# Latent attention: where the products for the maxima stand, who negates the maximum, and when GpSimd's second addition runs

**Trace summary.** How to read it: one execution, slowest core, us unless ns; L and a number is a source line. 1 busy time by engine, 2 the same in 40 slices (tenths; PEclk the granted TensorE clock), 3 DMA queues, 4 the chain that set the end, 5 groups by cost and what they waited for, 6 DMA issues and landing times. The chain is left out here.

```text
span 2381.4 us, 42995 instructions
## 1 busy us (share of the span) xinstructions
PE 2280.1 (96%) x17607; PEld 2024.0 (85%) x17607; DVE 1421.0 (60%) x2180; ACT 803.7 (34%) x1398; POOL 336.4 (14%) x291
## 2 busy tenths in 40 slices
PE   6999999999999999999888889998999999999997
PEld 5887779999999889998655569877999999998886
DVE  5331266533554566765666646768676676667877
ACT  5321132213333223324333444324223223234444
POOL 0000000001110001112466531000121121120001
PEclk9999999999999999999999989999999999999999
DMA  6325623235442533214101128421232232259434
GB/s 278 120 84 184 228 104 116 91 135 202 167 161 96 188 116 107 71 48 164 34 19 64 39 85 327 158 89 68 74 109 91 73 109 91 73 174 274 126 104 124
DMA packets 126875, 295.56 MB, mean 124 GB/s; under 512 B 19808, under 2 KB 63280, under 8 KB 117376
## 3 DMA queue, kind: packets, MB, share of 16 engines
q1 hardware_dynamic: 98112, 238.67, 29.8%
q10 hardware_dynamic: 24640, 39.46, 4.5%
q0 software_dynamic: 3968, 15.21, 1.7%
HBM read 207.83 MB, written 85.53 MB: 123 GB/s over the span
## 5 line engine op out<-in xcount | busy, mean ns | idle before, releaser
L62 PE MATMUL ps<-prj_w,h_hi 128*128 128x512 f32 (+1 forms) x864 | 254.9, 379 | 4.1 <-DVE h_lo L755 4.1
L62 PE MATMUL ps<-h_hi,fill_whi 128*128 128x384 f32 x672 | 235.2, 350 | 4.9 <-ACT fill_st L1119 2.4
L62 PE MATMUL ps<-wt 128*128 128x320 f32 (+2 forms) x1046 | 227.2, 327 | 2.3 <-DVE merged L3315 1.3
L62 PE MATMUL ps<-h_lo,fill_whi 128*128 128x384 f32 x672 | 226.1, 336 | 2.7 <-issue 2.7
L62 PE MATMUL ps<-h_hi,fill_wlo 128*128 128x384 f32 x672 | 226.5, 337 | 0.0
L62 PE MATMUL ps<-ys,mergedr 128*128 128x256 f32 (+1 forms) x1056 | 219.2, 296 | 0.4 <-issue 0.4
L62 PE MATMUL ps<-zb,mergedr 128*128 128x320 f32 (+2 forms) x764 | 200.4, 327 | 4.9 <-issue 2.7
L62 PE MATMUL ps<-zb,wt 128*128 128x384 f32 (+3 forms) x758 | 200.2, 325 | 0.0
L62 PEld LDWEIGHTS ps<-prj_w,h_hi 128*128 128x128 f32 x864 | 158.0, 190 | 42.7 <-issue 10.6
L62 PEld LDWEIGHTS ps<-wt 128*128 128x128 f32 x1046 | 179.6, 189 | 16.7 <-issue 2.6
L62 PEld LDWEIGHTS ps<-ys,mergedr 128*128 128x128 f32 x1056 | 174.2, 190 | 0.7 <-issue 0.7
(11 more groups left out here) (509 smaller groups left out, 4723.1 us busy)
## 6 DMA issues: line engine op xcount, KB each, us to landing
wraw<-in_w_ffn_in SPq DMA_DIRECT2D x22, 1024.0 KB, 5.2
prj_raw<-in_w_ada SPq DMA_DIRECT2D x16, 1024.0 KB, 5.8
fill_raw<-in_w_fill SPq DMA_DIRECT2D x30, 512.0 KB, 4.6
wtf<-a_dram SPq DMA_DIRECT2D x55, 256.0 KB, 2.6
bg_dram<-fill_st ACTq DMA_DIRECT2D x72, 192.0 KB, 2.0
xf<-bg_dram POOLq DMA_DIRECT2D x24, 576.0 KB, 7.1
tok_dram<-prj_tst ACTq DMA_DIRECT2D x45, 256.0 KB, 2.0
prj_raw<-in_w_tok SPq DMA_DIRECT2D x10, 1024.0 KB, 7.0
```

The costliest lines, as they stand in the source:

```text
L62: mm = pe.matmul(out, lhs[a], rhs[b], start=first and n == 0, stop=last and n == 2, skip_group_check=onto)
```

**Old kernel.**

- runs: 2383.01, 2387.59, 2388.78 us; median 2387.59
- profiled execution: 2383.17 us, its span 2381.4 us
- mean granted TensorE clock: 0.990
- busy share of the span: PE 96%, DVE 60%, ACT 34%, POOL 14%
- tiles 0 to 7 of latent attention: 1156.4 to 1404 us of the span

**Computes.**

```python
keys = jnp.concatenate([_apply_rope(ak, cos, sin), cache['k'].astype(ak.dtype)], axis=1)
vals = jnp.concatenate([av, cache['v'].astype(av.dtype)], axis=1)
y_at = _block_attention(_apply_rope(aq, cos, sin), keys, vals)
...
s = jnp.einsum('bqkgd,bskd->bkgqs', qblk, k).astype(jnp.float32) * scale
p = jax.nn.softmax(s, axis=-1).astype(v.dtype)
return jnp.einsum('bkgqs,bskd->bqkgd', p, v)
```

**Modification.** It has five parts. (1) PE's order inside a tile: visits go in pairs, and the product for a head's maximum (`head(h)`) stands on both sides of a pair and on both sides of each block of values. (2) `shifts(i, 1)` moves from the end of tile i - 1 to the start of tile i, and `queries(i + 2, 0)` is made at the end of tile i instead of at the start of tile i + 1; ScalarE's copies and `turn` follow, and waits for `norm` move with them. (3) VectorE's reduction writes the maximum negated into `qpart`, and the multiplication by -1, the tile `mx` and the semaphore `nm` go. (4) `next_split` for key group 1 of tile i + 1 comes after the first maximum of tile i, that for group 0 of tile i + 2 after the seventh; `norm_b` comes after the second. (5) GpSimd's second addition of two of the three trios waits until the split named beside it is done (`part`). Ahead of tile 0, `queries(1, 0)` takes the place of `shifts(0, 1)`.

```diff
-        turn = lambda i, k: 4 * i + k + (1 if 4 * i + k >= 2 else 0)
+        def turn(i, k):
+
+            if i == 0:
+                return (0, 1, 3, 5)[k]
+            return 4 * i + (0, 2, 3, 5 if i < LAST else 4)[k]
...
-            def add_trio(n):
+            def add_trio(n, split=None):
...
                 gp.wait_ge(sem["paired"], 2 * n + 1)
+                if split is not None and split[0] <= LAST:
+                    gp.wait_ge(sem["part"], 2 * split[0] + split[1] + 1)
                 gp.tensor_tensor(c[:], c[:], b[:], ALU.add).then_inc(sem["paired"], 1)
...
-                    add_trio(3 * i - 1)
+                    add_trio(3 * i - 1, (i + 1, 1))
...
-                add_trio(3 * i + 1)
+                add_trio(3 * i + 1, (i + 2, 0))
...
+                if kv == 0 and i >= 3:
+                    pe.wait_ge(sem["norm"], i - 2)
                 turn_queries(pe, kv, PT).then_inc(sem["ptm"], 1)
...
-                pe.wait_ge(sem["nm"], AH * i + G * kv + G)
+                pe.wait_ge(sem["mx"], AH * i + G * kv + G)
                 pe.wait_ge(sem["pte"], turn(i, 2 + kv))
-                if kv == 1 and i >= 2:
+                if kv == 1 and i == LAST:
                     pe.wait_ge(sem["norm"], i - 1)
...
+                shifts(i, 1)
+                head(0)
+                step(0)
+                step(1)
+                head(1)
                 if more:
-                    shifts(i + 1, 1)
-                else:
-                    sums(LASTG)
+                    queries(i + 1, 1)
+                step(2)
+                step(3)
+                head(2)
+                if i:
+                    sums(3 * i - 1)
+                values(i, 0)
+                head(3)
+                step(4)
+                step(5)
+                head(4)
+                if more:
+                    shifts(i + 1, 0)
+                step(6)
+                head(5)
+                if i:
+                    spread_sums(i - 1)
+                values(i, 1)
+                sums(3 * i)
+                head(6)
+                step(7)
+                step(8)
+                head(7)
+                if i + 2 <= LAST:
+                    queries(i + 2, 0)
+                values(i, 2)
+                sums(3 * i + 1)
...
-            shifts(0, 1)
+            queries(1, 0)
             for i in range(LAST + 1):
                 tile(i)
+            sums(LASTG)
...
-                v.tensor_reduce(mx[:, a % 2:a % 2 + 1], ps[:, 0:3, 0:TH], AX.XY, ALU.max).then_inc(sem["mx"], 1)
-                v.wait_ge(sem["mx"], AH * i + h + 1)
-                v.tensor_scalar(qpart[kv][:, a, 0:1], mx[:, a % 2:a % 2 + 1], -1.0, None, ALU.mult).then_inc(sem["nm"], 1)
+                v.tensor_reduce(qpart[kv][:, a, 0:1], ps[:, 0:3, 0:TH], AX.XY, ALU.max, negate=True).then_inc(sem["mx"], 1)
...
-                if 0 <= i < NT - 3:
-                    norm_b(i + 3)
                 for h in range(AH):
                     if i < LAST:
                         shift(i + 1, h)
+                    if 0 <= i < LAST and h == 0:
+                        next_split(i + 1, 1)
+                    if 0 <= i < NT - 3 and h == 1:
+                        norm_b(i + 3)
...
-                if i + 2 <= LAST:
-                    next_split(i + 2, 0)
-                    next_split(i + 2, 1)
+                    if i + 2 <= LAST and h == 6:
+                        next_split(i + 2, 0)
```

More of the change, by code:

```diff
@@ L1920, in attention @@
         prc = g.hole
-        mx = ph.sb("mx", [P, 2])
         ones, spread = ph.sb("ones", [P, 32]), ph.sb("spread", [P, G, HD])
@@ L1928, in attention @@
         names = ("load qload const knd kpow kout ktm kte qd qpow rope cpart qtm qte csmm cmx cex cptm cpte comm cdone "
-                 "part s1 mx nm ptm pte s2 ex pv paired sums rc spread norm evict yout0 yout1 kv dve mly mlw mlhi b0y1 b0y2 b0w b0yh b0wh b0yl b0wl b0mm b0ev b0out0 b0out1 b0out2 b0out3 b0out4 b0out5 b1lo")
+                 "part s1 mx ptm pte s2 ex pv paired sums rc spread norm evict yout0 yout1 kv dve mly mlw mlhi b0y1 b0y2 b0w b0yh b0wh b0yl b0wl b0mm b0ev b0out0 b0out1 b0out2 b0out3 b0out4 b0out5 b1lo")
         sem = {n: ph.sem(n) for n in names.split()}
@@ L2208, in spread_sums @@
                 if i < LAST:
-                    pe.wait_ge(sem["pte"], turn(i + 2, 2) + 1 if i + 2 <= LAST else turn(LAST, 3) + 1)
+                    pe.wait_ge(sem["pte"], (turn(i + 2, 2) if i + 2 <= LAST else turn(LAST, 3)) + 1)
                 else:
@@ L2220, in tile, with step, head @@
                 more = i < LAST
-                for j in range(NT):
+                def step(j):
                     for kv in range(KV):
                         scores(i, kv, j)
[L2224 to L2241, removed]
-                if more:
-                    shifts(i + 1, 1)
-                else:
-                    sums(LASTG)
+                def head(h):
+                    if more:
+                        shift_scores(i + 1, h)
+                shifts(i, 1)
[3 more added lines that the diff above has]
+                head(1)
+                if more:
+                    queries(i + 1, 1)
[9 more added lines that the diff above has]
+                head(4)
+                if more:
+                    shifts(i + 1, 0)
[13 more added lines that the diff above has]
+                sums(3 * i + 1)
             queries(0, 0)
@@ L2351, in tile @@
                 more = i < LAST
+                shifts(i, 1)
                 for j in range(NT):
                     exponentials(i, j)
-                    if more and j < 2:
-                        queries(i + 1, j)
+                    if more and j == 1:
+                        queries(i + 1, 1)
                     if more and j == 5:
```

**Estimate beforehand.** PE's work plus its waits bound each tile, 31.3 us falling to 28.2. Tile 0's 0.4, five tiles of 3.1 and tile 6's 3.6 sum to 19.5; from 2383.17 that gives 2363.7, forecast 2364, range 2355 to 2377.

**Effect.** New time over old: 0.9932, so faster.

The changed kernel takes 2371.53 us in the median of 4 runs (2367.95 to 2372.55), the kernel before 2386.99 us; the ratio is 0.9932, 95% interval 0.9920 to 0.9944. A second set of runs gave 2368.72 us against 2387.33 (ratio 0.9921, 0.9908 to 0.9935). The forecast was 2364, range 2355 to 2377. The profiled execution took 2371.3 us, its span 2369.5.

What follows compares the result with a forecast made beforehand.

Steps and rivals of the forecast that it cites:

- four pair waits: In each tile, a pair's second visit waits for the first's exponential: 1.47 us visit to visit where 0.94 is work.
- one wait for a maximum: Between heads 4 and 5 of a tile PE still waits 0.39 us, the only head wait left.
- asking for the split at 3.85: PE needs the first split 3.85 us into a tile; the split is done by 3.4, margin 0.45.
- lower bound from recorded idle: Gain per tile counted from recorded idle: 3.6 us goes, some waits come, 2.3 less a tile.
- slip of 1.0: Start of tile 0: shifts wait for ScalarE's copy of queries(1, 0) in the same bank, some 1.0 us later.
- lost race that I had feared: Tile 0: norm_a's last step meets a GpSimd addition again, delaying one maximum, costing up to 0.9 us.
- anchor: Starting time of the forecast: the profiled execution's 2383.17 us, 4.4 below the median of three runs, 2387.59.
- Locks elsewhere: Rival, chance 0.20: norm_a's last step blocked by an addition, or first split late; 0.9 to 1.3 us in seven tiles, 2370 to 2373.
- Dear pairs: Rival, chance 0.08: both visits of a pair take 1.47 us, 2.1 back a tile, 2377 us.
- larger gain: Rival, chance 0.04: the pairs' wait and head 5's come out at half, 1.3 us more a tile, 2355.
- slower reduction: Rival, chance 0.06: negated reduction longer by x; a second pass, x = 1.36, gives 2385; x = 2 gives 2409.
- 5x - 3.5 a tile: Loss per tile if each reduction takes x us longer, after the slack between heads; 3.3 us at x = 1.36.

Runs made afterwards that it cites:

- reduce_twice: The changed kernel with every maximum of latent attention taken twice, the first into a tile nobody reads: 2413.15 us, ratio to before 1.0110.
- multiply_back: The changed kernel with the maximum written plainly and multiplied by -1 in a second instruction, as before: 2368.53 us, ratio to before 0.9922.
- filled: The changed kernel with other PE work (sums, query transposes, spread) between the two visits of each pair: 2355.10 us, ratio to before 0.9869.

**Why the prediction came out as it did.**

**The bound.** Right: PE's work and its waits set the tile. What a kernel's eight tiles lost or gained in its profile, its median lost or gained too, to within some 4 us; only `reduce_twice` moved by more, since the maxima ahead of tile 0 are doubled as well.

**The layout of a tile.** 28.2 forecast, 28.34 measured. The four pair waits (1.47 us from visit to visit, forecast from tile 7) are 1.38 to 1.46 in tile 3; the visit behind each takes 1.06 or 1.07 to the next start and not the 0.94 of the sum, so the four pairs are 9.86 us in place of 9.74, which is most of what the tile is over. The one wait for a maximum is where it was put. (The sum that has PE asking for the split at 3.85 comes to 3.87; measured is 4.00.) The lower bound from recorded idle (2.3 a tile) was too low; starts were the better measure.

**The split and the hold.** Right, and shown from both sides: the hold alone gives 8.4 us, its absence takes all. The two splits need it in the new order, one in the old.

**The negated reduction.** Right at no cost (1,358 ns). That it gains nothing holds for the medians, also by itself (ratio 0.9999), and not for tile 0: there it decides the race of `norm_a`, worth 0.75 us in the new order and 0.2 in the old. The Trainium skill's "Vector Engine (DVE) Microarchitecture Reference", section 2.3, has the negation as a mask set when the instruction is decoded; the trace agrees, 1,358 against 1,357 ns.

**Tile 0 and its start.** The slip of 1.0 was 1.1; tile 0 came out at 26.69, without the lost race that I had feared, so 0.7 won instead of 0.4. The race was won by 0.13 us, and `multiply_back` shows what won it: the multiplication that is gone ahead of that step, which the rival named as one of the points against itself, while the sum took it at nothing.

**Tile 7.** Costed at nothing, it took 0.4 us more at the same mean clock; in the second profiles it is 32.04 us at 0.84 against 31.30 at 0.89. Why stays open. `filled` shows that there was more to win here than in any other tile (27.95 us, clock 1.00), which the forecast left out.

**The sum.** 18.4 measured in latent attention against 19.5 forecast: 0.8 from tiles 1 to 5, 0.2 from tile 6, 0.4 from tile 7, less 0.3 at the start.

**The step that was off** is the anchor: "I forecast 2364 and leave room above", taken from a profiled execution of 2383.17. That was among the fastest of the kernel before, whose medians are 2387 to 2388. From the first median of before, 2387.59, the same 19.5 gives 2368.1; from the later one the measured gain gives 2387.0 - 18.4 = 2368.6, and the second set has 2368.7. The first set lies 3 us above; that is within the interval and not explained. The range had room for it (4.4 us, for the runs' spread), so that it held is not luck; that 2364 missed by 5 to 8 us is the anchor for the most part.

**The rivals.** Locks elsewhere did not come (the last step of `norm_a` 0.17 us in all five cases; `norm_b` lost some 0.16 to the held addition, median 0.84 against 0.68, at no cost), but came in tile 0 as soon as VectorE had 0.15 us more to do (`multiply_back`), and in all five tiles when it had 1.36 more. The Trainium skill's "SBUF — State Buffer", section "Who interferes with whom", names two SBUF inputs as enough for the lock against a GpSimd instruction that reads SBUF. The trace agrees: `norm_b` has two, met the addition (over at 1252.63) and ended after it, at 1253.18. Dear pairs did not come: only the second visit is late. The larger gain did not come either: the waits of the pairs and of head 5 came out whole; it took other work between the visits to cover them. The slower reduction did not come; its arithmetic (5x - 3.5 a tile, 3.3 at x = 1.36) held in tiles 5 and 6, which have no `norm_a` (3.3 and 3.2 us more), and failed in tiles 0 to 4 (4.4 to 7.7 more); it left out the race of `norm_a`, and the rest of what it missed is open.

**What to carry to other kernels.**

When two engines cannot run a certain pair of operations together, hold the one that has slack until the other is done: one wait on GpSimd was worth 8.4 us by itself and decides whether the rest of the change pays. Where a chain of two engines returns one buffer, put one block of other work on each side of every link, small pieces too: pairs of visits left 0.5 us each, and sums, transposes and the spread between them brought 13.6 us more, 4.1 of them in the last tile, where the clock then stayed at the upper level. A small instruction can be worth more than its own time: 0.15 us of multiplication ahead of a race cost 2.2 us of VectorE and 0.75 us of the tile. Take a forecast's anchor from the median of the runs, not from the execution that happened to be profiled.

**What the runs showed of the hardware that I had not expected.**

Executions of the same code start latent attention between 1156.4 and 1160.4 us where nothing ahead is changed, and a stall at 868 us was followed in one execution by 5 us at the lower clock level, with 3.5 us of delay over the stretch, and in another, somewhat shorter, by neither. GpSimd's addition also grows when VectorE's work is already under way: the held addition took 2.71 us in the hold alone (1251.29), where `norm_b` had started at 1251.06, against 2.37.
